# Key, rate and value rows of an RWKV layer moved into place by DMAs in runs of 1 KB, and read with a step of 32 bytes

## The edit

The ScalarE copies are removed. VectorE's transpose now writes the staging half with the token as the outer and the block as the inner index, and SyncE issues, for each of keys, rates and values of a unit, eight DMAs of 32 partitions by 1 KB from the staging half to `k_rows`, `b_rows`, `v_rows`. TensorE reads those through a view in which neighbouring elements of a block are 32 bytes apart. SyncE's program, a plain list of loads before, walks the same rounds as the other engines. Who waits for a row now waits for the DMAs' semaphores. The parts of the diff that matter:

```diff
-        k_tok, b_tok, v_tok, ka = (several(f"r_{n}", 2, (P, N, C)) for n in ("kt", "bt", "vt", "ka"))
+        k_rows, b_rows, v_rows = (several(f"r_{n}", 2) for n in ("kt", "bt", "vt"))
+        k_tok, b_tok, v_tok = ([x[:].rearrange("p (t b) -> p b t", b=N) for x in two] for two in (k_rows, b_rows, v_rows))
+        ka = several("r_ka", 2, (P, N, C))
...
-        turned_ = [branch_a[:, n * HALF:(n + 1) * HALF].rearrange("p (b o t) -> p b o t", b=N, o=2) for n in range(2)]
+        staged = [branch_a[:, n * HALF:(n + 1) * HALF] for n in range(2)]
...
-        ai = Steps(nc, sems, "act_inverse", ["prod1", "prod2", "k_tok", "prod3", "b_tok", "prod4", "v_tok", "corner", "upper"])
+        ai = Steps(nc, sems, "act_inverse", ["prod1", "prod2", "prod3", "prod4", "corner", "upper"])
...
+        rows_in = {n: [sem(f"r_{n}_rows_in{i}") for i in range(2)] for n in "kbv"}
+        rows_count = lambda u: 128 * (u // 2 + 1)
...
+            def inverse(u):
+                i = u % 2
+
+                def moved(name, out, n):
+                    sp.wait_ge(di.sem, di.count(f"{name}_turn", u))
+                    if u >= 2:
+                        sp.wait_ge(pc.sem, pc.count(f"s{CH - 1}", u - 2))
+                    for hd in ab:
+                        for half in ab:
+                            for o in ab:
+                                sp.dma_start(out[group(2 * hd + o), half * T:(half + 1) * T],
+                                             staged[n % 2][group(2 * hd + half), o * T:(o + 1) * T]).then_inc(rows_in[name][i], 16)
+                return _rounds((5, lambda: moved("k", k_rows[i], 0)), (6, lambda: moved("b", b_rows[i], 1)), (7, lambda: moved("v", v_rows[i], 2)))
...
+            _walk((inverse, 1), (front, 2), (value, 2), (lora, 3), (gates, 0))
...
-                        pe.wait_ge(ai.sem, ai.count("v_tok", u))
+                        pe.wait_ge(rows_in["v"][i], rows_count(u))
...
+                        if c == 0:
+                            pe.wait_ge(rows_in["k"][i], rows_count(u))
+                            pe.wait_ge(rows_in["b"][i], rows_count(u))
...
-                def swapped(name, out, n):
-
-                    act.wait_ge(di.sem, di.count(f"{name[0]}_turn", u))
-                    if u >= 2:
-                        act.wait_ge(pc.sem, pc.count(f"s{CH - 1}", u - 2))
-                    src, dst = turned_[n % 2], out[:].rearrange("p b (o t) -> p b o t", o=2)
-                    A(out[:], src.rearrange("p b o t -> p b (o t)"), ACT.Copy).then_inc(swap.step(f"{n}"), 1)
-                    act.wait_ge(swap.sem, swap.count(f"{n}", u))
-                    for hd in ab:
-                        A(dst[lower(hd), :, 0, :], src[upper(hd), :, 1, :], ACT.Copy)
-                        op = A(dst[upper(hd), :, 1, :], src[lower(hd), :, 0, :], ACT.Copy)
-                    op.then_inc(ai.step(name), 1)
...
                 def turn(name, x, n):
                     if n == 2:
                         dve.wait_ge(dv.sem, dv.count("v", u))
-                        dve.wait_ge(ai.sem, ai.count("k_tok", u))
+                        dve.wait_ge(rows_in["k"][i], rows_count(u))
                     elif u >= 1:
-                        dve.wait_ge(ai.sem, ai.count(("v_tok", "b_tok")[n], u - 1))
-                    V.transpose(turned_[n % 2].rearrange("p b o t -> p (b o t)"), x[:]).then_inc(di.step(name), 1)
+                        dve.wait_ge(rows_in["vb"[n]][1 - i], rows_count(u - 1))
+                    V.transpose(staged[n % 2].rearrange("p (o t b) -> p b o t", o=2, b=N), x[:].rearrange("p (b o t) -> p b o t", o=2, b=N)).then_inc(di.step(name), 1)
```

More of the change, by code:

```diff
@@ L850, in _rwkv @@
         dc = Steps(nc, sems, "dve_chain", [f"{x}{c}" for c in chunks for x in "us"])
-        swap = Steps(nc, sems, "act_swap", ["0", "1", "2"])
         po, ao = Steps(nc, sems, "pe_own", ["scores"]), Steps(nc, sems, "act_own", ["up"])
@@ L860, in _rwkv @@
         gates_of = lambda u: [(n, r) for n, (unit, r) in enumerate(GATE_ROUNDS) if unit == u - UNITS]
+        by_half = lambda x: x[:].rearrange("p (b o t) -> p b o t", b=N, o=2)
+        rows_in = {n: [sem(f"r_{n}_rows_in{i}") for i in range(2)] for n in "kbv"}
+        rows_count = lambda u: 128 * (u // 2 + 1)
         zeroed, cleared, half_pars = sem("r_zeroed"), sem("r_cleared"), sem("r_half_pars")
@@ L916, in _ @@
         def _(sp):
[L917 to L920, removed]
-                    sp.dma_start(lora2[q % 2][:], d["rwkv_lora2"][pairs_of(q)].rearrange("j p t -> p j t")).then_inc(lora2_in[q % 2], 16)
[L922 to L927, removed]
@@ L928, in _, with load_raw, lora, second_rank @@
-            for n in range(len(GATE_BLOCKS)):
-                if n < 2:
+            def load_raw(n, q, j):
+                sp.dma_start(w_raw[j], d[f"w_rwkv_{n}"][QP * q + j]).then_inc(w_in[j], 16)
+            def lora(u):
+                q = u // QUARTERS
+                def second_rank():
+                    if q >= 2:
+                        sp.wait_ge(pl.sem, pl.count("a", QUARTERS * (q - 2) + QUARTERS - 1))
+                    sp.dma_start(lora2[q % 2][:], d["rwkv_lora2"][pairs_of(q)].rearrange("j p t -> p j t")).then_inc(lora2_in[q % 2], 16)
+                def values_weights():
+                    sp.wait_ge(wl["k"].sem, wl["k"].count("1", QP * q))
+                    load_raw("v", q, 0)
+                return _rounds(*([] if u % QUARTERS else ([(0, second_rank)] if q else []) + [(K_SPLITS[0] + 1, values_weights)]))
@@ new lines, in front, with values_weights, value, keys_weights @@
+            def front(u):
+                q = u // QUARTERS
+                def values_weights():
+                    sp.wait_ge(wl["k"].sem, wl["k"].count("1", QP * q + 1))
+                    load_raw("v", q, 1)
+                return _rounds(*([] if u % QUARTERS else [(K_SPLITS[1] + 1, values_weights)]))
+            def value(u):
+                q = u // QUARTERS
+                def keys_weights(j):
+                    sp.wait_ge(wl["v"].sem, wl["v"].count("1", QP * q + j))
+                    load_raw("k", q + 1, j)
+                return _rounds(*([] if u % QUARTERS or q == QUADS - 1 else [(r + 1, lambda j=j: keys_weights(j)) for j, r in enumerate(V_SPLITS)]))
@@ L931, in _, with gates, first_tile @@
+            def gates(u):
+                def first_tile():
                     sp.wait_ge(df.sem, df.count("norm_inv", LAST_U))
@@ L934, in _, with second_tile, later_tile @@
                         sp.wait_ge(x.sem, x.count("1", RWKV_PAIRS - 1))
-                    if n == 1:
-                        sp.wait_ge(di.sem, di.count("scores_b", LAST_U))
-                else:
+                    gate_ring.load(sp, 0)
+                def second_tile():
+                    sp.wait_ge(di.sem, di.count("scores_b", LAST_U))
+                    gate_ring.load(sp, 1)
+                def later_tile(n):
                     sp.wait_ge(pg.sem, pg.count(GATE_BLOCKS[n - 2]))
-                gate_ring.load(sp, n)
+                    gate_ring.load(sp, n)
+                at = {LAST_U - 1: ((0, first_tile), (2, second_tile), (8, lambda: later_tile(2)), (11, lambda: later_tile(3)))}
+                return _rounds(*at.get(u, ()))
+            _walk((inverse, 1), (front, 2), (value, 2), (lora, 3), (gates, 0))
         @block.tensor
@@ L1306, in last @@
                     A(solve_t[i][:, :, BASE:C], narrow(Y), ACT.Copy).then_inc(ai.step("upper"), 1)
-                return _rounds((1, values), *[(2 * l, lambda l=l: below(f"prod{l}", prod, half_blocks(Z))) for l in levels], (5, lambda: swapped("k_tok", k_tok[i], 0)),
-                               (7, lambda: swapped("b_tok", b_tok[i], 1)), (8, lambda: swapped("v_tok", v_tok[i], 2)),
+                return _rounds((1, values), *[(2 * l, lambda l=l: below(f"prod{l}", prod, half_blocks(Z))) for l in levels],
                                (10, lambda: below("corner", prod_last, narrow(Z))), (11, last))
@@ L1335, in gate @@
                     act.wait_ge(pg.sem, pg.count(name))
-                    act.wait_ge(ai.sem, ai.count("v_tok", LAST_U))
+                    for n_ in "bv":
+                        act.wait_ge(rows_in[n_][LAST_U % 2], rows_count(LAST_U))
                     A(branch_a[:, n % 2 * HALF:(n % 2 + 1) * HALF], gate_banks[n][:], ACT.Tanh, scale=0.5).then_inc(ag.step(name), 1)
```

## The computation

```python
def _rwkv7_scan(r, w, k, v, a_, b_):
    # S_t = S_{t-1} (diag(w_t) + a_t^T b_t) + v_t^T k_t,  y_t = S_t r_t
    def step(state, inp):
        rt, wt, kt, vt, at, bt = inp
        sa = jnp.einsum('bhvk,bhk->bhv', state, at)
        state = state * wt[:, :, None, :] + sa[..., None] * bt[:, :, None, :] + vt[..., None] * kt[:, :, None, :]
        y = jnp.einsum('bhvk,bhk->bhv', state, rt)
        return state, y
    ...
y = _rwkv7_scan(r4, decay.reshape(hs), k4, v4, -kk, kk * a4)
```

## Baseline

| what | value |
|---|---|
| time, median of 3 runs | 1011.53 us |
| the profiled execution, slowest core | span 1019.7 us |
| spans of the 8 cores | 990.5 to 1019.7 us |
| busy share: TensorE, VectorE, ScalarE, GpSimd | 91%, 55%, 48%, 7% |
| TensorE busy, 480 to 520 us / 560 to 600 us | 38.28 / 38.67 of 40 us |
| TensorE busy, 760 to 800 us | 32.18 of 40 us |
| ScalarE busy, 480 to 520 us / 560 to 600 us | 26.73 / 20.47 of 40 us |
| line 1291, copy of all, `r_bt` | 16 times, median 641 ns |
| 512 KB weight load into `r_spare`, issue to landing | 3.6 us |

### Profiler output for the unedited kernel

One profiled execution on the slowest core, in us unless ns is written; L12 is line 12 of the kernel. 1 busy time (PEld: TensorE's weight loads), 2 busy tenths in 40 slices (PEclk: granted clock), 3 DMA queues, 4 the chain that ended last, 5 costly groups with the idle time before them and its releaser, 6 DMA issues. The chain is left out here.

```text
span 1019.7 us, 36700 instructions; the slowest of 8 cores (990.5 to 1019.7 us)
## 1 busy us (share of the span) xinstructions
PE 926.5 (91%) x16525; PEld 759.2 (74%) x16525; DVE 558.4 (55%) x1314; ACT 491.3 (48%) x1142; POOL 66.9 (7%) x61
## 2 busy tenths in 40 slices
PE   4999999986999998999999999899997998879897
PEld 3887888785888887888888888788885554346675
DVE  4855320016645586656675656766563223149997
ACT  6735320024345555555666456744652212147885
POOL 0000000001000000000000000000000000014343
PEclk9999998876778999999999999999995899989999
DMA  9202226302000011000120000000004229988890
GB/s 277 79 1 93 73 83 247 129 1 68 22 3 4 4 50 44 5 3 4 30 65 4 3 4 24 25 4 4 4 5 166 85 84 303 326 304 302 299 345 39
DMA packets 13052, 92.15 MB, mean 90 GB/s; under 512 B 2656, under 2 KB 4320, under 8 KB 8416
## 3 DMA queue, kind: packets, MB, share of 16 engines
q1 hardware_dynamic: 12896, 89.81, 25.9%
HBM read 89.28 MB, written 0.52 MB: 88 GB/s over the span
## 5 line engine op out<-in xcount | busy, mean ns | idle before, releaser
L949 PE MATMUL r_ps<-hT_high,r_w_parts 128*128 128x256 f32 x1024 | 240.2, 310 | 16.1 <-ACT r_work L1228 15.4
L949 PEld LDWEIGHTS r_ps<-hT_high,r_w_parts 128*128 128x128 f32 x1024 | 180.7, 202 | 24.5 <-issue 15.0
L949 PE MATMUL r_ps<-hT_low,r_w_parts 128*128 128x256 f32 x512 | 150.3, 293 | 1.1 <-issue 1.1
L949 PEld LDWEIGHTS r_ps<-hT_low,r_w_parts 128*128 128x128 f32 x512 | 103.8, 203 | 0.0
L1897 DVE TENSOR_TENSOR t_w_low<-w_tail,t_w_high 128x512 fp32r<-128x512 f32 x96 | 92.6, 1033 | 0.1
L1834 ACT ACTIVATE t_w_high<-w_tail 128x512 fp32r<-128x512 f32 x128 | 73.9, 630 | 12.1 <-PE t_ps L1771 10.5
L1523 DVE COPY_PREDICATED r_inv<-c_pair_mask,r_ps 128x128 f32<-128x128 uint32 x64 | 21.2, 331 | 76.6 <-issue 76.6
L1043 PE MATMUL r_ps<-r_inv,r_belowT 32*32 32x16 f32 x4096 | 49.2, 181 | 12.5 <-issue 9.2
L1808 POOL TENSOR_TENSOR t_w_low<-w_tail,t_w_high 128x512 fp32r<-128x512 f32 x32 | 46.6, 1458 | 197.1 <-ACT t_w_high L1834 197.1
L1300 ACT ACTIVATE r_prod<-r_ps 128x128 f32<-128x128 f32 x64 | 17.8, 278 | 83.6 <-PE r_ps L1043 82.2
L1043 PEld LDWEIGHTS r_ps<-r_inv,r_belowT 32*32 32x32 f32 x4096 | 41.9, 106 | 19.3 <-issue 10.5
(11 more groups left out here) (336 smaller groups left out, 2105.9 us busy)
## 6 DMA issues: line engine op xcount, KB each, us to landing
w_tail<-in_w_tail SPq DMA_DIRECT2D x22, 2048.0 KB, 10.2
w_gla<-in_w_gla SPq DMA_DIRECT2D x8, 2048.0 KB, 8.8
x<-in_x SPq DMA_DIRECT2D x8, 512.0 KB, 13.8
r_spare<-in_w_rwkv_k SPq DMA_DIRECT2D x8, 512.0 KB, 3.6
r_spare<-in_w_rwkv_v SPq DMA_DIRECT2D x8, 512.0 KB, 3.6
r_work<-in_w_gates SPq DMA_DIRECT2D x2, 2048.0 KB, 9.3
r_spare<-in_w_gates SPq DMA_DIRECT2D x2, 2048.0 KB, 11.3
w_wa_al<-in_w_wa_al SPq DMA_DIRECT2D x1, 1024.0 KB, 12.5
```

What stands on the lines that cost most here:

```text
L949: mm = pe.matmul(out[:, pair_cols(j)], x[:, kt, :], y[:, kt, tok], start=kt + n == 0, stop=kt + n == KT + 1)
```

## Forecast, written ahead of the run

The prediction took TensorE to bound the kernel where the change acts. With stepped reads free, 1011.5 us less 3 us gained plus 5 us for VectorE's stand made about 1014 us; it predicted 1015 us, range 1000 to 1046.

## On the chip

New time over old: 1.0731, so slower.

The changed kernel took 1090.62 us (median of 4 runs, 1080.26 to 1111.38) against 1011.81 us before (4 runs, 1007.73 to 1019.64). The ratio is 1.0731, with a 95% interval of 1.0635 to 1.0828: 64 to 84 us were lost. Executions fall into two groups, one with a lower granted clock (the share of full speed that TensorE is given) and a longer time on the cores of one die or both; ratios compare the faster group alone, medians are of all.

The account below looks back on a forecast made before the run.

Parts of the forecast that it names:

- TensorE sets the pace: Between 320 and 800 us, TensorE was taken as busy in 32 to 39 of every 40 us, with few waits.
- the 3 us counted as a gain: ScalarE's swaps, 110 us over 16 units, go away; no TensorE wait is ended by one, so 3 us gained.
- I lean to little or none: TensorE's reads with a step of 32 bytes: little or no cost; under 10 us if half again on some products.
- the strongest rival: TensorE's stepped reads cost double, 30 us for the streamed ones: 1044 us; chance 0.38 for slower by over 1%.
- most is absorbed: VectorE's 2 to 3 us stand per unit before the value transpose falls mostly in idle time; 0.3 us each, 5 us.

## Afterwards

### Why the prediction was wrong

It said 1015 us, range 1000 to 1046; the kernel took 1090.62 us. The main cause is two costs of similar size, both on TensorE's path: reading the rows with a step of 32 bytes, and the wait of VectorE for the landing of the moved keys. The kernel before with nothing but the stepped reads took 1.0371 times the time of before (37 us). The changed kernel with the values staged apart, so that the wait is gone, took 1.0495 times the time of before instead of 1.0731 (24 us of wait); with no step anywhere, staging the values apart took it from 1.0399 to 1.0111 (29 us). The DMAs with neither step nor wait left 1.1% (11 us). 37 + 24 + 11 = 72 us, of 74 that the ratio of 1.0731 makes of 1011.8 us. Each of the first two terms is uncertain by 16 to 20 us, so that the sum comes this close is in part luck; that both costs are real is not.

- **TensorE sets the pace, and ScalarE's copies are not on its path: right.** ScalarE's busy time fell from 491.3 to 384.3 us and TensorE's largest wait for it stayed, 15.4 and 15.5 us. Whether the 3 us counted as a gain were there cannot be told: without steps and without the wait the kernel was still 1.1% slower than before.
- **"I lean to little or none" for the stepped read: wrong.** This is the first step that failed. The burst of 16 products that ends a chunk went from 0.61 to 1.12 us. The prediction named the doubled price of the streamed reads, 30 us, as the strongest rival, and that doubling is what the trace shows: with only the value rows stepped, four products took 0.21 us instead of 0.11 us, and every burst that streams values grew by 0.21 us, 26 us over 124 bursts (992 products stream the values, not 1050, as 64 load them as weights). In time that kernel lost 15 us, 7 to 23 within its interval. The prediction never put a price on the weight loads, though it counted 960 of them: they add 0.30 us to each of 60 bursts, 18 us. All stepped reads together cost 37 us, so the term that was put at nothing is half of the loss; how the 37 us divide between streams and loads is settled only roughly. The Trainium skill, "Advanced Engine Details and Errata", section SBUF Cachelines, says that a stream of accesses that each fall into another 16-byte line pays a penalty. The trace agrees: the steps are 32 bytes, and the product that reads two stepped operands went from 218 to 311 ns. By that rule a slower read was the one to expect.
- **"most is absorbed", 5 us, for VectorE's stand: wrong.** This is the second step that failed. The value transpose reuses the staging half of the keys, so VectorE had to stand until the DMAs had moved them. The landing was put at 5 to 6 us behind the key transpose and VectorE's stand at 2 to 3 us per unit. The issues of the eight DMAs took 5.26 us and the value transpose could begin 6.7 us behind the end of the key transpose (565.5 to 572.2); VectorE stood for 72.0 us in all, 4.5 us per unit. The prediction looked at one unit, in which VectorE had idled for 2.83 us behind the value transpose, and took this idle time for all. In that same unit VectorE now stood 4.25 us and its three transposes were 1.2 us longer, more than the idle time could hide: the chain's scaled products came 10.7 us behind the start of the key transpose instead of 8.2 us, and TensorE waited 2.68 us for them instead of 0.81 us. The next instructions in VectorE's order behind the wait are those that the chain needs, so over the stage TensorE stood 17.9 us (23.4 us on the slowest core) for the scaled products where it had stood 3.3 us. This term was put at 5 us and cost 24 to 29 us.
- **A wait was priced at its own length: too little.** After a wait of 2.68 us TensorE ran at a granted clock of 0.52 for 10 us. Between two kernels with no stepped read that differ in this wait and in the transpose's write, 24 us of full-speed time went that way on one core, beside 22.6 us of waiting, with 36.9 us between the spans. Between two kernels without any step that differ only in the wait, the clock of all cores makes about 18 us of the 29 us.
- **The transpose's stepped write was not in the sum.** It went from 708 to 1136 ns. Off the path it would cost nothing; behind a wait that holds TensorE it raised TensorE's wait for the scaled products from 14.2 to 25.7 us on one core. Its price in the kernel's time was not settled, since the runs of the kernel that would tell lie 43 us apart. With the wait gone, all steps together cost 3.8 points of the ratio and the stepped reads alone 3.7, so off the wait no cost of it is seen.
- What stays open is about half of the 11 us that the DMAs cost by themselves: TensorE waited 3.5 to 8.1 us for the landing of the value rows, and the rest has no cause shown.

### What to carry to other kernels

A layout that spares a DMA small runs can put the step into the operands of the engine that sets the pace: price both reads of a product, the streamed one and the weight load, per burst, before the copies it saves on an idle engine. When a transfer takes the place of an engine's copy in a shared staging buffer, ask what stands behind the next user of that buffer in its engine's order, and count issue time times the number of transfers, not one transfer's landing. A wait of 2 to 3 us on TensorE can cost more than its length, once as idle time and once as a lower clock after it: here 22.6 us of such waits went with a span 36.9 us longer. And idle time seen in one unit of a loop is no reserve for all of them: look at what stood behind it.

### What the runs showed of the hardware

- Weights of 64 x 64 fp32 read with a step of 32 bytes load in 213 ns instead of 135 ns. A burst of 16 products grew by 0.30 us for its 16 stepped loads and by 0.21 us for its 8 stepped streams (19 ns per load, 26 ns per stream); four products with a stepped stream took 0.21 us instead of 0.11 us.
- A 32 x 32 block transpose of 128 x 512 on VectorE takes 1136 ns when it writes with that step, 708 ns without.
- A DMA of 32 partitions by 1 KB within the on-chip memory landed 1.8 to 3.3 us after its issue (key rows, core 3). One issue on SyncE took 0.58 us at the median and the eight of the move shown took 5.26 us of its 6.7 us.
- On core 3 of the kernel with DMAs and no stepped read, nine of ten waits of TensorE between 1.2 and 3.3 us for the scaled products were followed by a granted clock of 0.50 to 0.67; after one of 2.68 us in the changed kernel it was 0.52 for 10 us.
